# Deferring the norm and transpose work of stages A1 and B into the matmul streams of a hybrid attention layer

## The diff under test

The stores of A1 and A2 go to the GpSimd queue instead of SyncE's. In A1 the norm of block b+2 is put on a list, and its eight steps are added one after every fourth matmul of block b. In B the groups become 256, 256, 256, 256 and 64 rows, with two buffers for the transposed rows; the loads and norm steps of the next group are put on a list and added behind the weight tiles and heads of the present group. The ring of weight tiles has three buffers instead of two.

```diff
--- before.py
+++ after.py
@@ -443,8 +443,10 @@
         def load(q, dst, src_ap):
             dma(q, dst.ap, src_ap, w=[dst])
 
+        store_q = ["pool"]
+
         def store(dst_ap, src):
-            dma("sp", dst_ap, src.ap, r=[src])
+            dma(store_q[0], dst_ap, src.ap, r=[src])
 
         def mm(out, lhsT, rhs, start, stop):
             S.add("pe", lambda e: e.matmul(out.ap, lhsT=lhsT.ap, rhs=rhs.ap, start=start, stop=stop,
@@ -801,14 +803,16 @@
         ROPK = A.alloc((17 * 128,), F32)
         ropek_o = cf_off["ropek"][0]
         load("sp", ROPK.v(), constf[:, ropek_o:ropek_o + 17 * 128])
-        xs_ring = Ring(A, 2, (2048,), F32)
+        xs_ring = Ring(A, 3, (2048,), F32)
         xn_ring = Ring(A, 2, (2048,), BF16)
         aT_ring = Ring(A, 3, (16, 128), BF16)
-        ss_ring = Ring(A, 6, (16,), F32)
+        ss_ring = Ring(A, 8, (16,), F32)
         ckvf_ring = Ring(A, 2, (576,), F32)
         tmp_ring = Ring(A, 2, (128,), F32)
 
-        def a1_stage0(blk):
+        a1_q = []
+
+        def a1_stage0(blk, defer=True):
             (j, tok0, T) = blk
             pT = slice(0, T)
             xs = xs_ring.next()
@@ -816,21 +820,31 @@
             aT = aT_ring.next()
             ss = ss_ring.next()
             load("sp", xs.v(p=pT), x_nat[tok0:tok0 + T, :])
-            norm_transpose(xs, T, 0, lambda c0, c1: aT.v(slice(c0, c1), slice(0, T)), PSB[4], PSB[5], ss, xn)
+            norm_transpose(xs, T, 0, lambda c0, c1: aT.v(slice(c0, c1), slice(0, T)), PSB[4], PSB[5], ss, xn,
+                           defer=(a1_q if defer else None))
             return aT
 
-        a1_next = a1_stage0(nat_blocks[0])
+        def a1_fill(n):
+            for _ in range(min(n, len(a1_q))):
+                a1_q.pop(0)()
+
+        a1T = {0: a1_stage0(nat_blocks[0], False), 1: a1_stage0(nat_blocks[1], False)}
         for bidx, (j, tok0, T) in enumerate(nat_blocks):
             pT = slice(0, T)
-            aT = a1_next
-            if bidx + 1 < len(nat_blocks):
-                a1_next = a1_stage0(nat_blocks[bidx + 1])
+            aT = a1T[bidx]
+            if bidx + 2 < len(nat_blocks):
+                a1T[bidx + 2] = a1_stage0(nat_blocks[bidx + 2])
             Pc = PS[j % 2]
             Pr = PS[2 + j % 2]
             for k in range(16):
                 mm(Pc.v(p=pT), aT.v(k, slice(0, T)), Wn1.v(k, slice(0, 512)), k == 0, k == 15)
+                if k % 4 == 3:
+                    a1_fill(1)
             for k in range(16):
                 mm(Pr.v(slice(0, 128), p=pT), aT.v(k, slice(0, T)), Wn1.v(k, slice(512, 640)), k == 0, k == 15)
+                if k % 4 == 3:
+                    a1_fill(1)
+            a1_fill(100)
             ss2 = ss_ring.next()
             act(junk.v(slice(0, 512), p=pT), Pc.v(p=pT), AF.Square, accum=ss2.v(slice(0, 1), p=pT))
             act(ss2.v(slice(1, 2), p=pT), ss2.v(slice(0, 1), p=pT), AF.Sqrt, scale=1.0 / 512, bias=EPS)
@@ -878,16 +892,16 @@
         S.add("act", lambda e: e.mul(out=_o.ap, in_=_i.ap, mul=-1.0), r=[_i], w=[_o])
         cp("dve", r3(32, 64), w3(128, 160))
         c_qnT = A.alloc((4, NOWN), BF16)
-        aTg = A.at(mixT.base, (16, 512), BF16)
-        cqf = A.alloc((4, 512), F32)
-        sqb = A.alloc((4, 512), BF16)
-        rsb = A.alloc((512,), F32)
-        sgb_ring = Ring(A, 2, (512,), F32)
-        wt_ring = Ring(A, 2, (16, 128), BF16)
-        xs_ring = Ring(A, 1, (2048,), F32)
+        aTg2 = [A.at(mixT.base, (16, 256), BF16), A.at(mixT.base + 16 * 256 * 2, (16, 256), BF16)]
+        cqf = A.alloc((4, 256), F32)
+        sqb = A.alloc((4, 256), BF16)
+        rsb = A.alloc((256,), F32)
+        sgb_ring = Ring(A, 2, (256,), F32)
+        wt_ring = Ring(A, 3, (16, 128), BF16)
+        xs_ring = Ring(A, 2, (2048,), F32)
         xnB = A.alloc((2048,), BF16)
-        ss_ring = Ring(A, 4, (16,), F32)
-        t_ring = Ring(A, 2, (512,), F32)
+        ss_ring = Ring(A, 8, (16,), F32)
+        t_ring = Ring(A, 2, (256,), F32)
         pbank = [0]
 
         def next_bank():
@@ -895,15 +909,36 @@
             pbank[0] += 1
             return b
 
-        for (t0, N) in ((0, 512), (512, 512), (1024, 64)):
+        b_groups = [(0, 256), (256, 256), (512, 256), (768, 256), (1024, 64)]
+        b_q = []
+
+        def b_norm(gi, defer=True):
+            (t0, N) = b_groups[gi]
+            aTg_ = aTg2[gi % 2]
             nb = (N + 127) // 128
             for bi in range(nb):
                 T = min(128, N - bi * 128)
                 xs = xs_ring.next()
                 ss = ss_ring.next()
-                load("sp", xs.v(p=slice(0, T)), x_own[t0 + bi * 128:t0 + bi * 128 + T, :])
-                norm_transpose(xs, T, 0, lambda c0, c1, bi=bi, T=T: aTg.v(slice(c0, c1), slice(bi * 128, bi * 128 + T)),
-                               PSB[6], PSB[7], ss, xnB)
+
+                def ld(xs=xs, T=T, bi=bi):
+                    load("sp", xs.v(p=slice(0, T)), x_own[t0 + bi * 128:t0 + bi * 128 + T, :])
+                if defer:
+                    b_q.append(ld)
+                else:
+                    ld()
+                norm_transpose(xs, T, 0, lambda c0, c1, bi=bi, T=T: aTg_.v(slice(c0, c1), slice(bi * 128, bi * 128 + T)),
+                               PSB[6], PSB[7], ss, xnB, defer=(b_q if defer else None))
+
+        def b_fill(n):
+            for _ in range(min(n, len(b_q))):
+                b_q.pop(0)()
+
+        b_norm(0, False)
+        for gi, (t0, N) in enumerate(b_groups):
+            aTg = aTg2[gi % 2]
+            if gi + 1 < len(b_groups):
+                b_norm(gi + 1)
             tk = slice(t0, t0 + N)
             nn = slice(0, N)
             lm("B norm done")
@@ -915,6 +950,7 @@
                     mm(P.v(nn), wt.v(k), aTg.v(k, nn), k == 0, k == 15)
                 cp("dve", cqf.v(m, nn), P.v(nn))
                 act(sqb.v(m, nn), P.v(nn), AF.Square)
+                b_fill(1)
             lm("B cq mm done")
             Pss = PS[4]
             for m in range(4):
@@ -933,6 +969,7 @@
                 sg = sgb_ring.next()
                 act(sg.v(nn), P.v(nn), AF.Silu)
                 stt(mixT.v(8 + f, tk), sg.v(nn), GV.v(slice(36 + f % 2, 37 + f % 2)), mixT.v(8 + f, tk), ALU.mult, ALU.mult)
+                b_fill(2)
             lm("B rg done")
             for h in range(8):
                 P = next_bank()
@@ -950,6 +987,8 @@
                 tt("dve", ta.v(nn, p=h64), Px.v(nn, p=h64), ROPQ.v(0, tk, p=h64), ALU.mult)
                 tt("dve", tb.v(nn, p=h64), Pxr.v(nn, p=h64), ROPQ.v(1, tk, p=h64), ALU.mult)
                 tt("dve", q_ropeT.v(h, tk, p=h64), ta.v(nn, p=h64), tb.v(nn, p=h64), ALU.add)
+                b_fill(1)
+            b_fill(1000)
         lm("B end")
         dbg("qn", q_nopeT.v())
         dbg("qr", q_ropeT.v(p=slice(0, 64)))
@@ -1108,6 +1147,7 @@
             return finish()
         A.release(m_tail)
 
+        store_q[0] = "sp"
         hB = A.alloc((5, D), F32)
         tmpB = A.alloc((5, D), F32)
         fT = A.alloc((16, 576), BF16)
```

## The program it belongs to

```python
a = rms_norm(h, g_pre_mix); z = a @ w_in
c_q, c_kv, k_r, q_g, k_g, v_g, g_lr, r_g = jnp.split(z, idx, axis=-1)
c_q = rms_norm(c_q, g_q); q = c_q @ w_uq          # stage B
c_kv = rms_norm(c_kv, g_kv); k_r = rope(k_r)      # stage A1, also outputs
o_gla, S = gla_chunk(S0, q_g, k_g, v_g, log_a)    # stage A2
o_g = rms_norm(o_gla, g_gla) * silu(r_g)          # gate r_g: stage B
mix = concat(mla_attend(...), o_g) @ w_out        # stages C, D
...
```

## Where the time went without the edit

| what | value |
|---|---|
| time, median of 2 runs | 4202.38 us (4114.26 and 4290.51) |
| time of the profiled execution | 4126.05 us |
| span of its slowest core | 4124.5 us (cores 4053.9 to 4124.5) |
| busy PE / DVE / ACT / POOL | 71% / 24% / 19% / 10% |
| granted TensorE clock, mean of the cores | 0.837 to 0.845 |
| stage A1, from the chain | about 764 to 1107 us |
| stage B, from the chain | about 1107 to 1449 us |
| w_in tiles of A2, A1 and B together | 36 issues on the GpSimd queue with 512 KB written, median 6.9 us to landing |
| x_own loads | 16 issues, 1024 KB, median 11.2 us to landing |

### Its profile

How to read it: one execution, slowest core, us unless ns; L and a number is a source line. 1 busy time by engine, 2 the same in 40 slices (tenths; PEclk the granted TensorE clock), 3 DMA queues, 4 the chain that set the end, 5 groups by cost and what they waited for, 6 DMA issues and landing times.

```text
span 4124.5 us, 43505 instructions; the slowest of 8 cores (4053.9 to 4124.5 us)
## 1 busy us (share of the span) xinstructions
PE 2923.0 (71%) x15815; PEld 1362.0 (33%) x16056; DVE 984.7 (24%) x1628; ACT 787.5 (19%) x1619; POOL 403.1 (10%) x425
## 2 busy tenths in 40 slices
PE   4776767444366456777888668988886875888877
PEld 1333333222222222333355424343342222333333
DVE  1333433322223232211122122011103203011132
ACT  1333333211211111121222130100001102100011
POOL 0000000000010100000001011122121111222211
PEclk8888888566677667888877788999998987999998
DMA  7000000411475730000046659999995498999996
GB/s 152 29 31 21 31 6 6 124 66 66 95 92 77 70 45 0 1 1 1 1 58 80 114 80 83 106 111 96 103 103 77 74 184 81 129 128 124 125 115 117
DMA packets 580224, 309.58 MB, mean 75 GB/s; under 512 B 461535, under 2 KB 565552, under 8 KB 571760
## 3 DMA queue, kind: packets, MB, share of 16 engines
q0 software_dynamic: 559216, 226.34, 50.3%
q1 hardware_dynamic: 20800, 80.43, 5.8%
HBM read 516.65 MB, written 16.40 MB: 129 GB/s over the span
## 4 chain that ended last, share of the span: by engine, by line
PE 52%; DMA 21%; DVE 10%; issue 8%; ACT 7%; another core or an unknown queue 1%; DVEq 0%; SPq 0%; ACTq 0%; POOL 0%; POOLq 0%
PE ps L450 49%; DMA arena<-w_up 8%; ACT arena L468 4%; DMA arena<-w_in 4%; DVE arena L471 4%; PE ps L455 3%; DMA arena<-w_gate 2%; DVE arena L478 2%; DMA arena<-x_nat 2%; DVE arena L485 2%; DVE arena L495 2%; ACT arena L490 2%; DMA arena<-w_out 1%; DMA arena<-x_own 1%; DMA arena<-c_ckv 1%
## 5 line engine op out<-in xcount | busy, mean ns | idle before, releaser
L450 PE MATMUL ps<-arena 128*128 128x512 bf16 (+7 forms) x14064 | 2718.7, 343 | 664.1 <-DVE arena L471 135.1
L450 PEld LDWEIGHTS ps<-arena 128*128 128x128 bf16 (+4 forms) x14305 | 1227.1, 107 | 2143.3 <-issue 1348.0
L468 ACT ACTIVATE arena<-ps 128x512 f32<-128x512 f32 (+7 forms) x653 | 301.5, 466 | 1807.1 <-PE ps L450 1711.7
L455 PE MATMUL ps<-arena 128*128 128x128 bf16 (+2 forms) x1751 | 217.7, 265 | 524.0 <-DVE arena L478 315.2
L471 DVE TENSOR_TENSOR arena<-arena,ps 128x512 f32<-128x512 f32 (+3 forms) x276 | 161.4, 610 | 1216.1 <-PE ps L450 1103.5
L455 PEld LDWEIGHTS ps<-arena 128*128 128x128 bf16 (+2 forms) x1751 | 138.8, 116 | 605.4 <-issue 593.7
L471 DVE TENSOR_TENSOR arena<-ps,arena 128x512 bf16<-128x512 bf16 (+6 forms) x392 | 239.8, 638 | 96.2 <-PE ps L455 73.0
L468 ACT ACTIVATE arena<-arena 128x2048 bf16<-128x2048 f32 (+6 forms) x208 | 167.0, 811 | 249.2 <-DVE arena L471 107.4
L471 DVE TENSOR_TENSOR arena<-arena 128x512 bf16<-128x512 bf16 (+8 forms) x131 | 97.1, 741 | 394.3 <-ACT arena L468 383.6
L490 ACT COPY arena<-ps 64x128 bf16<-64x128 bf16 (+4 forms) x239 | 86.4, 389 | 422.0 <-PE ps L450 258.2
L490 ACT CAST arena<-ps 128x512 bf16<-128x512 f32 (+5 forms) x155 | 79.6, 513 | 402.0 <-PE ps L450 402.0
(11 more groups left out here) (24 smaller groups left out, 312.1 us busy)
## 6 DMA issues: line engine op xcount, KB each, us to landing
arena<-w_gate POOLq DMA_DIRECT2D x88, 512.0 KB, 11.1
arena<-w_up POOLq DMA_DIRECT2D x88, 512.0 KB, 12.6
arena<-x_nat SPq DMA_DIRECT2D x32, 1024.0 KB, 4.9
arena<-w_down POOLq DMA_DIRECT2D x64, 512.0 KB, 7.3
arena<-w_in POOLq DMA_DIRECT2D x36, 512.0 KB, 6.9
arena<-x_own SPq DMA_DIRECT2D x16, 1024.0 KB, 11.2
arena<-c_ckv POOLq DMA_DIRECT2D x16, 1024.0 KB, 9.5
arena<-w_out POOLq DMA_DIRECT2D x32, 512.0 KB, 7.3
```

Of the source, the lines that this page charges most:

```text
L450: S.add("pe", lambda e: e.matmul(out.ap, lhsT=lhsT.ap, rhs=rhs.ap, start=start, stop=stop, skip_group_check=True), r=[lhsT, rhs], w=[out])
L455: S.add("pe", lambda e: e.transpose(out=out.ap, in_=in_.ap, identity=ident.ap), r=[in_, ident], w=[out])
L468: S.add("act", lambda e: e.activation(out=out.ap, in_=in_.ap, func=func, **kw), r=r, w=w)
```

## A guess before measuring

In A1 no engine is full and a block's chain of load, norm and matmuls bounds it; B turns from norm and load in turn to a DMA stream. 4126 - 125 (A1) + 45 (B) = 4046 us; predicted 4050, range 3980 to 4125.

## On the chip

The edit saved 3.2% of the run time.

The changed kernel took 3995.67 us (median of 11 runs, 3956.0 to 4162.78), the kernel before 4125.84 us (median of 10 runs beside it, 4090.4 to 4304.61). The ratio is 0.9678, 95% interval [0.9632, 0.9724]: 3.2% faster, or 133 of 4126 us.

A forecast was written before the change was run, and what follows sets the result against it.

The forecast's parts named there:

- The size of A1's gain: In A1, load and norm of x leave the chain, about 13 us a block stay; seventeen blocks save about 125 us.
- the price of a weight tile in B: In B, a weight tile takes 5.5 us, between 6.2 and 4.8; 57 tiles behind a start of 38 us take 314.
- the loss of 5 to 85 us that was forecast: In B, range of the forecast loss by the two tile rates, around 45 us more (about 387 instead of 342).
- The direction of the forecast: In B, norms go under the streams, but 60 weight tiles instead of 36 make it 45 us longer.
- the larger chance: For the whole kernel, 0.52 for a time within 2% of the kernel before.
- The strongest case named on the other side: B loses 90 us or more at 6.2 us a tile, A1 wins only 60; ends near 4155 us; no own chance.

## Looking back

### Why the prediction was right in A1 and wrong in B

**The main cause is A1.** Putting the new A1 and the store queue beside the old stage B gave a landing of w_uk, the start of attention, at 1337.9 us; the whole change gave 1335.3 and the kernel before 1457.6. So 120 of the 122 us that are won ahead of attention come without any of the changes in B. A1 itself, the stage of the latent keys, went from 333 to 206 us.

**The size of A1's gain was right.** The prediction took the load and the norm of x off the chain of a block, left 13 us of matmuls, transposes and latent norm, and so saved about 125 us in 17 blocks. A1 lost 127. On one core, from the matmuls of the first block to those of the last, a block took 19.7 us before and 11.7 us now. That is 8.0 us less in sixteen steps where 7.4 us in seventeen were forecast; that the two small errors nearly cancel is luck. About 2 us of what a block still takes are the deferred norm's own work on VectorE, which the latent norm waits for. The gain needed both halves of the change. Moving only the stores to another queue took A1 to 271 us: the loads of x then run ahead, but norm, matmuls and latent norm still wait for each other. Deferring the norms with the stores left where they were took it to 246 us: the load of block b+2 then sits in the queue behind a store that waits for the latent norm.

**One term was missing in A1.** The prediction moved the stores at no cost. They now stand ahead of A1's weight load in the GpSimd queue, and A1 begins at 779 us instead of 767. With the stores put back it began at 764 us. The wait in the queue was moved from the loads of x, where it came back in every block, to one weight load, where it costs 12 us once. The Trainium skill (DMA: Bandwidth & Descriptors, Issuing engines are not separate DMA queues) says that DMAs from all issuing engines share the same 16 DMA engines, so that another issuer saves only issue time. The traces agree in so far as nothing here points to more bandwidth from the second queue (a load of the rows of x for A2 and A1 took 4.9 us in the median before and after), but the 62 us that the other issuer alone gave in A1 show that the order within an issuer's queue, with a wait at its head, is worth more than issue time.

**The step that failed is the price of a weight tile in B.** The prediction read the last group of the kernel before, where the DMA engines were busy 0.95 of the time at 85 GB/s, as a stream near its limit, 6.2 us a tile. That was misread: its row of 50 us, up to 1450, runs on after the last tile has landed, as these windows of the profiled core of the kernel before show (stretch, length, busy of each engine, clock, DMA share, GB/s).

```profile
1389.50:1445.20 55.70, 9.65 (x152) 8.20 (x149) 4.09 (x15) 3.74 (x12) 11.37 (x10) 0.50 1.06 95
1445.30:1450.00 4.70, 4.54 (x64) 3.88 (x64) 1.95 (x10) 0.96 (x5) 0.00 (x0) 0.50 0.00 0
```

While tiles were loaded the core moved 95 GB/s, ten tiles in 55.7 us or 5.6 us each, and it was the slowest of the eight, whose median was 5.1 us. Between 6.2 us and the rate of the later weight stages the prediction took 5.5 us for the 57 tiles behind the start, and 25 us for the loads of x on top, 339 us in all. In the profiled core of the changed kernel the wait for the fourth tile ended at 1024.8 us and that for the last, 56 tiles on, at 1317.4 us: 293 us with the loads of x in them, where the prices of the prediction give 333. These 40 us are most of the 53 us by which B was missed: it was forecast to lose 45 us and gained 8.

**The cause is the third weight buffer, which the prediction did not price.** With two buffers put back in the changed kernel, B took 416 us instead of 349, 59 us more than before the change. This is within the loss of 5 to 85 us that was forecast. With a third buffer as its only edit the old stage B, beside the new A1, took 303 us instead of 356. Halving the groups and hiding the norms, both with three buffers, cost 46 us together (303 to 349). The direction of the forecast was thus right for these two: groups of half the size, with 24 more tiles, cost 71 us (303 to 374), and hiding the norms gives back 25. What had been left out is that a third load in flight takes 53 us off the old B and 67 off the new one. Part of that is a faster stream: in the group of 64 rows a tile took 4.8 us with two buffers and 4.2 us with three in the changed kernel, which over 60 tiles would be 36 us, an estimate. Part is the tile more that the ring brings in under each group's query matmuls. The two were not measured apart.

**The sum.** Forecast was 4126 - 125 + 45 = 4046 us, with 4050 named. The changed kernel took 3995.67 us, inside the range of 3980 to 4125 but near its lower end, and the outcome was faster by over 2%, to which the prediction gave 0.42 and not the larger chance. Its range for B, 5 to 85 us lost, does not hold the 8 us gained; the total is inside because A1 came out as forecast and the range was wide. The strongest case named on the other side, 4155 us, took 90 us lost in B at 6.2 us a tile and only 60 us won in A1. Moving the stores alone did give only 62 us in A1, but even the ring of two buffers lost 59 us in B and not 90.

### What to carry to other kernels

A store that waits for its data holds back every load behind it in the same queue; before moving it, look at what will stand behind it in the new queue. To hide a norm under matmuls, check both that its data can arrive early and that each engine's program order lets it start early, since one half alone gave 62 and the other 87 of 127 us here. And a busy DMA share near one beside a two-deep ring is no proof that the stream is full: try one more buffer before paying for it in other ways, as the old grouping with three buffers was faster in its stage (303 us) than all the interleaving (349 us).

### What the runs showed of the hardware that was not expected

The rate of the weight loads rose with the number in flight at a DMA share that already read as full. In the group of 64 rows of stage B TensorE needs 1.0 us a tile, and a load is issued once a buffer is free. From the issue of the first load that waits for a buffer to the landing of the last, two buffers gave 95 GB/s at a share of 1.06 in the profiled core of the kernel before, and 107 GB/s at 1.15 on a core of the changed kernel with its ring cut to two; three gave 121 GB/s at 1.35 on the same core of the changed kernel. The windows of the last two:

```profile
1309.10:1358.70 49.60, 9.47 (x148) 8.19 (x148) 4.00 (x15) 5.21 (x14) 11.40 (x10) 0.54 1.15 107
1278.20:1317.40 39.20, 8.73 (x142) 7.45 (x138) 4.00 (x15) 5.22 (x14) 10.27 (x9) 0.55 1.35 121
```

Over the eight cores the medians are 5.1, 4.8 and 4.2 us a tile. The cores of the two kernels with two buffers overlap (4.7 to 5.6 and 4.7 to 5.1 us), so no difference between these two is shown; with three every core was below both (3.7 to 4.4 us).

A single load took longer meanwhile: over stage B the median from issue to landing was 7.6 us with two buffers and 10.5 us with three on that core, and the stage, in the median of the cores, was still 67 us shorter.
